# An expert loop of 40 counted rounds, nested as ten groups of four on all five engines

## The chip, the core and the metric

The kernel runs on one core of a Trainium2 chip. A core has five engines with instruction streams of their own: TensorE (PE; its weight loads are listed as PEld), VectorE (DVE), ScalarE (ACT), GpSimd (POOL) and SyncE (SP), which only issues transfers here. Each stream is run by a sequencer, which does register arithmetic, branches and waits on semaphores by itself and hands the other instructions to its engine. Sixteen DMA engines move data. The metric is the time of one execution on the device in microseconds (us); lower is better.

## What is computed

The reference is one step of a decoder layer for a prompt of 256 tokens and 32 sample tokens, all in float32: a combined projection, two kinds of attention, a layer norm, a mixture of experts and a second layer norm. Only the experts matter here. Each of the 288 tokens picks one of four groups and two of its eight experts; each expert is a SwiGLU of 2048 x 512:

```
def hier_moe(u, w_gr, b_gr, w_er, b_er, w_gate, w_up, w_down):
    ...
    for e in range(N_EXPERTS):
        hid = jax.nn.silu(h @ w_gate[e]) * (h @ w_up[e])
        y = y + dense_gate[:, e:e + 1] * (hid @ w_down[e])
```

## The kernel before

The tokens' 576 choices are sorted by expert into blocks of 64 slots (`B`). The number of blocks is known only on the chip: `plan` holds the expert of each block and the number of blocks, and every engine reads that number into a register, `nblocks`. At most 40 blocks (`NBLK`) can occur, so each engine runs a counted loop of 40 rounds (SyncE of 39, from 1), and an If around the body skips the rounds from `nblocks` on. With the inputs that are timed, 25 blocks occur. The rounds of the engines are tied together by semaphores whose thresholds are worked out from the round's number.

A round, engine by engine:
- SyncE (L427 to L432, issue in `put_expert`, L407) reads the block's expert and issues its weights in 12 transfers of 1 MB: four of w_gate, four of w_up, four of w_down. Each waits until TensorE has used the buffer's content of the round before (`moe_used`); there are eight `ring` slots and four `mslot` areas, one buffer for each of the 12. The first expert is loaded ahead of the loop.
- GpSimd (L581 to L586) gathers the next block's 64 rows.
- TensorE (L1158 to L1193) multiplies the rows with w_gate and w_up (L1165), in between adds the block before to its tokens (`combine`, L1147 and L1153), turns the next block's rows (L1117), turns the hidden values (L1183) and multiplies them with w_down (L1190).
- ScalarE (L1454 to L1463) computes the silu, copies the next rows and half of the results.
- VectorE (L2046 to L2068) adds `combine`'s columns up (`add_up`, L2033 to L2039), multiplies (L2053), copies the turned hidden values (L2055), prepares the next spreading and copies the other half of the results.

Ahead of VectorE's loop stand a copy of four columns (L2022) and the load of `nblocks` (L2027). Behind the loop ScalarE loads a function table (L1466) and makes four copies (L1469); TensorE adds the last block up (L1201 and L1212); VectorE waits for ScalarE's copies, then runs L2077, L2078, L2080 and the second layer norm to the end of the kernel.

The loops have this form on every engine, here TensorE's:

```
with pe.Fori(0, NBLK) as i:
    with pe.If(i < nblocks):
        pe.wait_ge(x_copied, i + 1)
```

Of the kernel before, what the change touches and what calls it, by code (L numbers as in the profile page):

```python
# [21 lines left out]
ALU = mybir.AluOpType  # L22
# [17 lines left out]
NL = NG + NE  # L40
B = 64
NBLK = NE + (2 * T) // B - 1
CH = 32
SLOTS = 8
MOE_CHUNKS = 12
# [5 lines left out]
def layer(nc, xT, cT, w_ada, b_adaT, b_g2, w_in, w_o, w_r, b_r, lb_logits, norms, sb_bias,  # L51
          ln1, ln2, cache_k, cache_v, page_table, state, w_gate, w_up, w_down,
          y_p, y_s, k_p, v_p, s_p, k_s, v_s, s_s, u2_rows):
    with ExitStack() as ctx:
# [289 lines left out]
        def _(sp):  # L344
# [52 lines left out]
            def put_expert(e, c, signal):  # L397

                dst = ring[:, c, :] if c < SLOTS else mslot[c - SLOTS]
                if c < 8:  # L400
                    w, q = (w_gate, w_up)[c // 4], c % 4
                    src = w[bass.ds(e, 1)].rearrange("e (p t) n -> p (e t) n", p=P)[:, 4 * q:4 * q + 4, :]
                    dst = dst.rearrange("p (t n) -> p t n", t=4)
                else:
                    q = c - 8
                    src = w_down[bass.ds(e, 1)].rearrange("e f n -> (e f) n")[P * q:P * (q + 1), :]
                sp.dma_start(dst, src).then_inc(signal, 16)  # L407
# [16 lines left out]
            with sp.If(first > 0):  # L424
                for c in range(MOE_CHUNKS):
                    put_expert(first, c, moe_loaded[c])
            with sp.Fori(1, NBLK) as i:  # L427
                with sp.If(i < nblocks):
                    e = sp.value_load(plan[0:1, bass.ds(i, 1)], min_val=0, max_val=NE - 1)
                    for c in range(MOE_CHUNKS):  # L430
                        sp.wait_ge(moe_used, i * MOE_CHUNKS + (c + 1))
                        put_expert(e, c, moe_loaded[c])  # L432

            sp.wait_ge(k_stored, 3 * 16)
            sp.wait_ge(v_stored, 3 * 16)
# [8 lines left out]
        def _(pool):  # L444
# [121 lines left out]
            def gather(n):  # L566
                pool.wait_ge(idx_ready, n)
                pool.sem_inc(wait_carrier, 1)
                nc.gpsimd.indirect_dma_start(out=xg, out_offset=None, in_=u2_rows[:],  # L569
                                             in_offset=bass.IndirectOffsetOnAxis(idx1[:, 0:1], 0),  # L570
                                             bounds_check=T - 1, oob_is_err=False).then_inc(gathered, 16)
# [6 lines left out]
            for q in range(4):  # L578
                pool.dma_start(ln2s[32 * q:32 * q + 32, :, :],
                               ln2[:, 512 * q:512 * (q + 1)].partition_broadcast(32)).then_inc(late_loaded, 16)  # L580
            with pool.Fori(0, NBLK) as i:  # L581
                with pool.If(i < nblocks):
                    pool.wait_ge(gathered, i * 16 + 16)
                    nc.gpsimd.tensor_copy(idx1[:], idxs[:, bass.ds(i + 1, 1)]).then_inc(idx_ready, 1)
                    pool.wait_ge(x_turned, i + 1)
                    gather(i + 2)  # L586

            pool.wait_ge(gathered, nblocks * 16 + 16)

# [1 line left out]
        def _(pe):  # L591
# [521 lines left out]
            def turn_rows(n):  # L1113
                pe.wait_ge(gathered, n * 16)
                pe.sem_inc(wait_carrier, 1)
                for m in range(KC):
                    last = nc.tensor.transpose(ps[:, m // 8, B * (m % 8):B * (m % 8 + 1)], xg[:, P * m:P * (m + 1)],  # L1117
                                               ident[0:B, 0:B])
                last.then_inc(x_turned, 1)

            def spread_columns(values):
                for v in values:
                    for i, (t0, tn) in enumerate(TILES):
                        last = mm(ps[:, 4 + v, t0:t0 + tn], ones[0:tn, :], diag[0:tn, v, i, 0:tn],
                                  start=True, stop=True)
                return last
# [28 lines left out]
                                      tile_position=(B * (q // 2), 32 * q))  # L1155
                    last.then_inc(comb_pe, 1)

            with pe.Fori(0, NBLK) as i:  # L1158
                with pe.If(i < nblocks):
                    pe.wait_ge(x_copied, i + 1)  # L1160
                    for c in range(8):
                        pe.wait_ge(moe_loaded[c], i * 16 + 16)
                        for t in range(4):
                            for s in range(2):
                                last = mm(ps[B * s:B * (s + 1), 2 + c // 4, 0:256], xgT[:, 4 * (c % 4) + t, :],  # L1165
                                          ring[:, c, 512 * t + 256 * s:512 * t + 256 * (s + 1)],
                                          start=(c % 4 == 0 and t == 0), stop=(c % 4 == 3 and t == 3))
                        last.then_inc(moe_used, 1)
                        if c == 0:
                            with pe.If(i > 0):  # L1170
                                combine(i)
                    with pe.If(i < 1):
                        pe.wait_ge(tt_act, 20)
                        pe.wait_ge(xr_dve, 4)
                        pe.wait_ge(diag_ready, 2)
                        spread_columns((0, 1, 2, 3)).then_inc(where_pe, 1)
                    turn_rows(i + 2)
                    pe.wait_ge(hid_dve, i + 2)
                    pe.wait_ge(spread_ready, 1)
                    pe.wait_ge(sum_dve, i * 5 + 6)  # L1180
                    pe.sem_inc(wait_carrier, 1)
                    for cb in range(2):
                        last = nc.tensor.transpose(ps[:, 4, P * cb:P * (cb + 1)], hid[:, P * cb:P * (cb + 1)], ident[:])  # L1183
                    last.then_inc(hT_pe, 1)
                    pe.wait_ge(hT_dve, i + 1)
                    for q in range(4):
                        pe.wait_ge(moe_loaded[8 + q], i * 16 + 16)
                        for nn in range(2):
                            for s in range(2):
                                last = mm(ps[B * s:B * (s + 1), 5 + nn, :], hT[:, q % 2, B * (q // 2):B * (q // 2 + 1)],  # L1190
                                          mslot[q][:, 1024 * s + 512 * nn:1024 * s + 512 * (nn + 1)],
                                          start=(q == 0), stop=(q == 3))
                        last.then_inc(moe_used, 1)  # L1193
            pe.wait_ge(y_act, nblocks * 2 + 2)
            pe.wait_ge(y_dve, nblocks * 2 + 2)
            pe.wait_ge(spread_ready, nblocks + 1)
# [24 lines left out]
        def _(act):  # L1221
# [229 lines left out]
                nc.scalar.copy(xgT, ps[:, 0:2, :].rearrange("p a (m s) -> p (a m) s", s=B)).then_inc(x_copied, 1)  # L1451

            copy_rows(1)
            with act.Fori(0, NBLK) as i:  # L1454
                with act.If(i < nblocks):
                    act.wait_ge(moe_used, i * MOE_CHUNKS + (MOE_CHUNKS + 4))
                    act.wait_ge(hid_dve, i + 1)
                    A(hsil, ps[:, 2, 0:256], ACT.Silu).then_inc(sil_act, 1)  # L1458
                    copy_rows(i + 2)
                    act.wait_ge(moe_used, i * MOE_CHUNKS + 2 * MOE_CHUNKS)  # L1460
                    nc.scalar.copy(yout[:, 512:1024], ps[:, 6, :]).then_inc(y_act, 1)  # L1461
                    act.wait_ge(y_dve, i * 2 + 3)
                    nc.scalar.copy(yout[:, 0:512], ps[:, 5, :]).then_inc(y_act, 1)  # L1463


            nc.scalar.preload_act_table_set("natural_log_exp_and_others")  # L1466
# [36 lines left out]
        def _(dve):  # L1503
# [539 lines left out]
                for j in range(5):  # L2043
                    add_piece(n, j)

            with dve.Fori(0, NBLK) as i:  # L2046
                with dve.If(i < nblocks):
                    with dve.If(i > 0):
                        add_up(i)
                    dve.wait_ge(sil_act, i + 1)  # L2050
                    dve.wait_ge(moe_used, i * MOE_CHUNKS + (MOE_CHUNKS + 8))
                    dve.wait_ge(hT_pe, i + 1)
                    v.tensor_tensor(hid, hsil, ps[:, 3, 0:256], ALU.mult).then_inc(hid_dve, 1)  # L2053
                    dve.wait_ge(hT_pe, i + 2)
                    v.tensor_copy(hT, ps[:, 4, 0:256].rearrange("p (c s) -> p c s", s=P)).then_inc(hT_dve, 1)  # L2055

                    dve.wait_ge(spread_step, i * 2 + 1)
                    v.scalar_tensor_tensor(spread1, where[:, 0, :], slotid[:, 0:1], where[:, 2, :],
                                           ALU.is_equal, ALU.mult)
                    v.scalar_tensor_tensor(spread, where[:, 1, :], slotid[:, 0:1], where[:, 3, :],  # L2060
                                           ALU.is_equal, ALU.mult).then_inc(spread_step, 1)
                    dve.wait_ge(spread_step, i * 2 + 2)
                    v.tensor_scalar(slotid[:, 0:1], slotid[:, 0:1], float(B), None, ALU.add).then_inc(spread_step, 1)
                    v.tensor_tensor(spread, spread, spread1, ALU.add).then_inc(spread_ready, 1)
                    dve.wait_ge(moe_used, i * MOE_CHUNKS + 2 * MOE_CHUNKS)
                    v.tensor_tensor(yg[:, 0:512], ps[:, 5, :], g2p[:, 0:512], ALU.mult).then_inc(y_dve, 1)  # L2066
                    dve.wait_ge(y_act, i * 2 + 3)
                    v.tensor_tensor(yg[:, 512:1024], ps[:, 6, :], g2p[:, 512:1024], ALU.mult).then_inc(y_dve, 1)  # L2068


            dve.wait_ge(g2_act, 3)
# [122 lines left out]
```

## Time and profile before

| | us |
|---|---|
| median of three runs | 1731.6 (1730.43 to 1731.76) |
| the profiled execution, its own time | 1728.13 |
| its span, first to last instruction | 1726.0 |
| PE busy | 1568.4 (91%) |
| DVE busy | 532.8 (31%) |
| ACT busy | 203.7 (12%) |
| POOL busy | 88.4 (5%) |

All times in rows are counted from the start of the span. Busy shares do not count register, branch, semaphore and DMA-issuing instructions; such instructions carry a q behind the engine's name in the views that list them (ACTq, DVEq, SPq, PEldq). In the chain that ended last, time in which an engine waits for nothing that the profile shows is called "issue"; that holds the pauses between sequencer instructions too.

### The profile page before, as it was taken

Reading aid. Unit: us, or ns where it says so; the run is one execution under the profiler, and the core shown is the slowest. Engines: PE = TensorE matmul, PEld = TensorE weight load, DVE = VectorE, ACT = ScalarE, POOL = GpSimd, SP = SyncE. Lnnn points to the kernel's source line nnn. Section 1 sums busy time; section 2 is a strip of 40 time slices with the busy share of each in tenths; the row PEclk is TensorE's granted clock in tenths of the full one; section 3 lists DMA queues with packets and bytes.
Section 4 is the critical chain, followed back from the end, with each engine's and each line's share of the span. In section 5 each row is a group of like instructions: output and inputs, shape, how many; then the busy total and the mean of one; then the engine's idle time right before and its main releaser. Section 6 shows DMA issues by size and latency. Waiting matters only on the chain.

```text
span 1726.0 us, 24825 instructions
## 1 busy us (share of the span) xinstructions
PE 1568.4 (91%) x9617; PEld 896.4 (52%) x9617; DVE 532.8 (31%) x948; ACT 203.7 (12%) x343; POOL 88.4 (5%) x174
## 2 busy tenths in 40 slices
PE   3799999999999998999977999999989889899893
PEld 0256666535777754577745444444435444344351
DVE  0110029611322324422164332323223232232325
ACT  0000010200000013320043000000000000100002
POOL 3000000000111100010001000000000000000000
PEclk8799999999999899899987999999999999999997
DMA  9999988875444363454336999999999999999991
GB/s 362 422 416 400 370 316 318 324 292 209 158 135 153 132 221 121 172 207 153 137 152 243 361 419 409 415 425 424 414 400 418 399 417 415 406 424 419 418 386 61
DMA packets 79394, 537.01 MB, mean 311 GB/s; under 512 B 10385, under 2 KB 10561, under 8 KB 18065
## 3 DMA queue, kind: packets, MB, share of 16 engines
q1 hardware_dynamic: 72146, 507.62, 73.5%
q0 software_dynamic: 6576, 26.35, 4.5%
q10 hardware_dynamic: 624, 2.36, 0.3%
q8 instruction: 35, 0.57, 0.1%
q14 instruction: 13, 0.11, 0.0%
HBM read 533.40 MB, written 11.80 MB: 316 GB/s over the span
## 4 chain that ended last, share of the span: by engine, by line
PE 71%; DMA 17%; DVE 5%; SPq 3%; ACT 2%; issue 2%; ACTq 0%; DVEq 0%
PE ps L616 15%; PE ps L1165 14%; DMA ring<-w_gate 12%; PE ps L1008 7%; PE ps L1190 6%; PE ps L629 6%; PE ps L600 4%; PE ps L1147 3%; SPq L407 3%; DMA ring<-w_ada 3%; DMA arena<-w_in 2%; PE ps L686 2%; PE ps L662 1%; PE ps L1117 1%; DVE arena L2037 1%
## 5 line engine op out<-in xcount | busy, mean ns | idle before, releaser
L1165 PE MATMUL ps<-ring,arena 128*64 128x256 f32 x3200 | 358.8, 383 | 21.2 <-DMA ring<-w_gate 20.0
L1165 PEld LDWEIGHTS ps<-ring,arena 128*64 128x64 f32 x3200 | 227.6, 138 | 167.8 <-DMA ring<-w_gate 33.3
L616 PE MATMUL ps<-arena,ring 128*128 128x288 f32 x1024 | 256.9, 409 | 0.0
L616 PEld LDWEIGHTS ps<-arena,ring 128*128 128x128 f32 x1024 | 191.9, 190 | 69.7 <-issue 18.4
L1190 PE MATMUL ps<-arena 128*64 128x512 f32 x800 | 181.5, 601 | 20.2 <-DVE arena L2055 12.9
L600 PE MATMUL ps<-ring,silu_c 128*32 128x512 f32 x768 | 103.7, 658 | 38.0 <-POOLq L513 19.4
L1008 PE MATMUL ps<-arena,ring 128*128 128x288 f32 x512 | 124.7, 406 | 0.0
L1190 PEld LDWEIGHTS ps<-arena 128*64 128x64 f32 x800 | 54.5, 138 | 131.2 <-issue 93.0
L629 PE MATMUL ps<-ring,arena 128*128 128x512 f32 x256 | 117.0, 605 | 1.3 <-ACT arena L1263 0.7
L1147 PE MATMUL ps<-arena 64*128 64x512 f32 x384 | 104.5, 636 | 12.3 <-DVE arena L2037 10.7
L1008 PEld LDWEIGHTS ps<-arena,ring 128*128 128x128 f32 x512 | 97.2, 190 | 26.8
L2053 DVE TENSOR_TENSOR arena<-arena,ps 128x256 f32<-128x256 f32 x25 | 10.5, 421 | 264.9 <-PE ps L1165 263.1
L629 PEld LDWEIGHTS ps<-ring,arena 128*128 128x128 f32 x256 | 47.4, 193 | 61.1 <-issue 57.9
L1147 PEld LDWEIGHTS ps<-arena 64*128 64x128 f32 x384 | 31.0, 184 | 86.4 <-issue 86.4
L600 PEld LDWEIGHTS ps<-ring,silu_c 128*32 128x32 f32 x768 | 21.1, 114 | 102.0 <-issue 57.6
L2066 DVE TENSOR_TENSOR arena<-ps,arena 128x512 f32<-128x512 f32 x25 | 17.3, 691 | 156.2 <-PE ps L1190 156.2
L2037 DVE TENSOR_TENSOR arena<-arena,ps 128x1024 f32<-128x1024 f32 x48 | 58.6, 1221 | 11.3 <-PE ps L1147 8.5
L569 POOL DMA_INDIRECT arena<-u_rows,idx x26 | 29.8, 1147 | 531.9 <-PE ps L1117 530.1
L1451 ACT COPY arena<-ps 128x1024 f32<-128x1024 f32 x26 | 26.3, 1013 | 197.8 <-PE ps L1117 197.8
L1458 ACT ACTIVATE arena<-ps 128x256 f32<-128x256 f32 x25 | 9.6, 385 | 313.1 <-PE ps L1165 313.1
L1461 ACT COPY arena<-ps 128x512 f32<-128x512 f32 x25 | 14.7, 586 | 188.7 <-PE ps L1190 188.7
L662 PE MATMUL ps<-arena 128*128 128x288 f32 x128 | 33.4, 422 | 2.8 <-DMA arena<-w_in 2.8
(451 smaller groups left out, 1263.0 us busy)
## 6 DMA issues: line engine op xcount, KB each, us to landing
ring<-w_gate SPq DMA_DIRECT2D x100, 1024.0 KB, 23.5
ring<-w_up SPq DMA_DIRECT2D x100, 1024.0 KB, 25.8
arena<-w_down SPq DMA_DIRECT2D x100, 1024.0 KB, 26.4
ring<-w_ada SPq DMA_DIRECT2D x96, 1024.0 KB, 10.6
ring<-w_in SPq DMA_DIRECT2D x52, 1024.0 KB, 6.5
ring<-w_o SPq DMA_DIRECT2D x16, 1024.0 KB, 6.3
ring<-cache_k SPq DMA_DIRECT2D x16, 512.0 KB, 4.4
ring<-cache_v SPq DMA_DIRECT2D x16, 512.0 KB, 4.3
```

The lines of the kernel that those rows point to most:

```text
L407: sp.dma_start(dst, src).then_inc(signal, 16)
L569: nc.gpsimd.indirect_dma_start(out=xg, out_offset=None, in_=u2_rows[:], in_offset=bass.IndirectOffsetOnAxis(idx1[:, 0:1], 0), bounds_check ...
L600: last = mm(ps[32 * j:32 * j + 32, 0, :], silu_c[:, t, :], ring[:, slot, 512 * j:512 * (j + 1)], start=(t == 0), stop=(t == KC - 1))
L616: last = mm(ps[:, bank, 0:T], ring[:, slot, P * t:P * (t + 1)], uT[:, t, :], start=(t == 0), stop=(t == KC - 1))
L629: mm(ps[:, 4 + i, :], uT[:, 4 * (c % 4) + t, t0:t0 + tn], ring[:, slot, 512 * t:512 * (t + 1)], start=(c % 4 == 0 and t == 0), stop=(c % 4 ...
L662: last = mm(ps[:, 4 + i, 0:T], w_first[:, i, P * t:P * (t + 1)], uT[:, t, :], start=(t == 0), stop=(t == KC - 1))
L686: last = mm(ps[:, 4 + c % 4, 0:T], ring[:, n % SLOTS, P * t:P * (t + 1)], uT[:, t, :], start=(t == 0), stop=(t == KC - 1))
L1008: last = mm(ps[:, 4 + m % 4, 0:T], ring[:, n % SLOTS, P * k:P * (k + 1)], mixT[:, k, :], start=(k == 0), stop=(k == KC - 1))
L1147: last = mm(ps[0:tn, ((5, 6), (4, 7))[nn][r], :], spread[rows, t0:t0 + tn], yg[rows, 512 * nn:512 * (nn + 1)], start=True, stop=True, tile ...
L1165: last = mm(ps[B * s:B * (s + 1), 2 + c // 4, 0:256], xgT[:, 4 * (c % 4) + t, :], ring[:, c, 512 * t + 256 * s:512 * t + 256 * (s + 1)], s ...
L1190: last = mm(ps[B * s:B * (s + 1), 5 + nn, :], hT[:, q % 2, B * (q // 2):B * (q // 2 + 1)], mslot[q][:, 1024 * s + 512 * nn:1024 * s + 512 ...
L2037: return v.tensor_tensor(w, w, ps[:, 5:7, :], ALU.add).then_inc(sum_dve, 1)
```

## The change

The counted loop of each engine becomes two: ten groups, and in each four rounds. The body stands in the inner loop, the round's number is outer * 4 + inner, and an If around the inner loop skips a group whose first round has no block. The If around the body stays. SyncE's loop now counts from 0, and an If inside leaves out round 0. The bodies are the same but for their indentation. Cut to its core:

```
+assert NBLK % 4 == 0
...
-            with sp.Fori(1, NBLK) as i:
-                with sp.If(i < nblocks):
-                    e = sp.value_load(plan[0:1, bass.ds(i, 1)], min_val=0, max_val=NE - 1)
...
+            with sp.Fori(0, NBLK // 4) as outer:
+                with sp.If(outer * 4 < nblocks):
+                    with sp.Fori(0, 4) as inner:
+                        i = outer * 4 + inner
+                        with sp.If(i < nblocks):
+                            with sp.If(i > 0):
+                                e = sp.value_load(plan[0:1, bass.ds(i, 1)], min_val=0, max_val=NE - 1)
...
-            with pe.Fori(0, NBLK) as i:
-                with pe.If(i < nblocks):
-                    pe.wait_ge(x_copied, i + 1)
...
+            with pe.Fori(0, NBLK // 4) as outer:
+                with pe.If(outer * 4 < nblocks):
+                    with pe.Fori(0, 4) as inner:
+                        i = outer * 4 + inner
+                        with pe.If(i < nblocks):
+                            pe.wait_ge(x_copied, i + 1)
...
```

The loops of GpSimd, ScalarE and VectorE change as TensorE's does.

## Rows read from the trace of the kernel before

**Rows 1.** Page, chain that ended last: share of the span by engine.
```profile
PE 71%; DMA 17%; DVE 5%; SPq 3%; ACT 2%; issue 2%; ACTq 0%; DVEq 0%
```

**Rows 2.** Windows: stretch, us, busy us of PE, PEld, DVE, ACT, POOL, PEclk, DMA share, GB/s.
```profile
956.00:960.00 4.00, 4.00 (x18) 1.18 (x16) 0.00 (x0) 0.00 (x0) 0.18 (x1) 0.79 0.52 125
964.00:966.00 2.00, 2.00 (x20) 0.63 (x17) 0.57 (x2) 0.53 (x1) 0.00 (x0) 1.00 0.76 283
...
972.00:974.00 2.00, 2.00 (x22) 1.35 (x20) 0.01 (x1) 0.00 (x0) 0.00 (x0) 1.00 0.70 213
...
991.00:1100.00 109.00, 105.28 (x782) 54.12 (x778) 34.72 (x56) 9.71 (x16) 4.21 (x7) 1.00 1.01 415
...
1400.00:1600.00 200.00, 180.48 (x1286) 88.01 (x1284) 56.91 (x96) 16.43 (x25) 9.41 (x14) 1.00 1.01 416
```

**Rows 3.** SyncE's issues (ns min/median/max, first to last start), 963:1110, then 1195:1665.
```profile
L407 SPq DMA_DIRECT2D arena<-w_down x21: 332/333/333, 963.3 to 1107.7; - x21
...
L407 SPq DMA_DIRECT2D arena<-w_down x61: 333/1927/6196, 1194.3 to 1662.1; - x61
```

**Rows 4.** Chain in order of time (start us, us, what): one empty pass of ScalarE.
```profile
1691.91 0.04 ACTq L1454
...
1692.06 0.03 ACTq L1454
...
1692.12 0.05 ACTq L1455
...
1692.29 0.04 ACTq L1454
...
1692.35 0.04 ACTq L1454
```

**Rows 5.** Loop instructions after the last block: ACT, DVE, PE (columns as in rows 3).
```profile
L1454 ACTq ALU_OP  x16: 35/35/35, 1691.8 to 1698.4; - x16
...
L2046 DVEq COMPARE_BRANCH  x16: 50/56/66, 1691.8 to 1699.8; - x16
...
L1158 PEldq COMPARE_BRANCH  x16: 86/218/218, 1689.0 to 1700.2; - x16
```

**Rows 6.** Chain in order of time, behind the loop.
```profile
1698.45 0.04 ACTq L1454
...
1698.52 1.28 ACT L1466
...
1701.70 0.62 ACT arena L1469
...
1702.61 0.70 DVE arena L2077
```

**Rows 7.** Chain in order of time, VectorE's entry into its loop.
```profile
952.29 0.04 DVEq L2046
...
952.37 0.06 DVEq L2047
...
952.47 0.08 DVEq L2048
...
952.80 0.05 DVEq L2051
...
952.89 0.02 DVEq L2052
```

**Rows 8.** TensorE around 1046 to 1050 us: its sequencer's instruction, the array's timeline.
```profile
L1162 PEldq FUSED_REGOPS  x1: 37/37/37, 1046.0 to 1046.0; - x1
...
1049.60 1.90 PE L1165 MATMUL ps<-ring,arena 128*64 128x256 f32 x16
```

**Rows 9.** DMA queues (packets, MB, share of 16 engines), 958:1700, then 880:958.
```profile
q1 hardware_dynamic: 40324, 293.64, 96.1%
q0 software_dynamic: 1842, 4.29, 2.1%
...
q8 instruction: 4, 0.07, 0.4%
```

More of the change, by code:

```diff
@@ L426, in _ @@
                     put_expert(first, c, moe_loaded[c])
-            with sp.Fori(1, NBLK) as i:
-                with sp.If(i < nblocks):
-                    e = sp.value_load(plan[0:1, bass.ds(i, 1)], min_val=0, max_val=NE - 1)
-                    for c in range(MOE_CHUNKS):
-                        sp.wait_ge(moe_used, i * MOE_CHUNKS + (c + 1))
-                        put_expert(e, c, moe_loaded[c])
+            with sp.Fori(0, NBLK // 4) as outer:
[5 more added lines that the diff above has]
+                                e = sp.value_load(plan[0:1, bass.ds(i, 1)], min_val=0, max_val=NE - 1)
+                                for c in range(MOE_CHUNKS):
+                                    sp.wait_ge(moe_used, i * MOE_CHUNKS + (c + 1))
+                                    put_expert(e, c, moe_loaded[c])
             sp.wait_ge(k_stored, 3 * 16)
@@ L580, in _ @@
                                ln2[:, 512 * q:512 * (q + 1)].partition_broadcast(32)).then_inc(late_loaded, 16)
[L581 to L586, printed above, removed]
+            with pool.Fori(0, NBLK // 4) as outer:
+                with pool.If(outer * 4 < nblocks):
+                    with pool.Fori(0, 4) as inner:
+                        i = outer * 4 + inner
+                        with pool.If(i < nblocks):
+                            pool.wait_ge(gathered, i * 16 + 16)
+                            nc.gpsimd.tensor_copy(idx1[:], idxs[:, bass.ds(i + 1, 1)]).then_inc(idx_ready, 1)
+                            pool.wait_ge(x_turned, i + 1)
+                            gather(i + 2)
             pool.wait_ge(gathered, nblocks * 16 + 16)
@@ L1156, in combine @@
                     last.then_inc(comb_pe, 1)
-            with pe.Fori(0, NBLK) as i:
-                with pe.If(i < nblocks):
-                    pe.wait_ge(x_copied, i + 1)
[L1161 to L1193, printed above, removed]
@@ new lines, in _ @@
+            with pe.Fori(0, NBLK // 4) as outer:
+                with pe.If(outer * 4 < nblocks):
+                    with pe.Fori(0, 4) as inner:
+                        i = outer * 4 + inner
+                        with pe.If(i < nblocks):
+                            pe.wait_ge(x_copied, i + 1)
+                            for c in range(8):
+                                pe.wait_ge(moe_loaded[c], i * 16 + 16)
+                                for t in range(4):
+                                    for s in range(2):
+                                        last = mm(ps[B * s:B * (s + 1), 2 + c // 4, 0:256], xgT[:, 4 * (c % 4) + t, :],
+                                                  ring[:, c, 512 * t + 256 * s:512 * t + 256 * (s + 1)],
+                                                  start=(c % 4 == 0 and t == 0), stop=(c % 4 == 3 and t == 3))
+                                last.then_inc(moe_used, 1)
+                                if c == 0:
+                                    with pe.If(i > 0):
+                                        combine(i)
+                            with pe.If(i < 1):
+                                pe.wait_ge(tt_act, 20)
+                                pe.wait_ge(xr_dve, 4)
+                                pe.wait_ge(diag_ready, 2)
+                                spread_columns((0, 1, 2, 3)).then_inc(where_pe, 1)
+                            turn_rows(i + 2)
+                            pe.wait_ge(hid_dve, i + 2)
+                            pe.wait_ge(spread_ready, 1)
+                            pe.wait_ge(sum_dve, i * 5 + 6)
+                            pe.sem_inc(wait_carrier, 1)
+                            for cb in range(2):
+                                last = nc.tensor.transpose(ps[:, 4, P * cb:P * (cb + 1)], hid[:, P * cb:P * (cb + 1)], ident[:])
+                            last.then_inc(hT_pe, 1)
+                            pe.wait_ge(hT_dve, i + 1)
+                            for q in range(4):
+                                pe.wait_ge(moe_loaded[8 + q], i * 16 + 16)
+                                for nn in range(2):
+                                    for s in range(2):
+                                        last = mm(ps[B * s:B * (s + 1), 5 + nn, :], hT[:, q % 2, B * (q // 2):B * (q // 2 + 1)],
+                                                  mslot[q][:, 1024 * s + 512 * nn:1024 * s + 512 * (nn + 1)],
+                                                  start=(q == 0), stop=(q == 3))
+                                last.then_inc(moe_used, 1)
@@ L1453, in _ @@
             copy_rows(1)
[L1454 to L1463, printed above, removed]
+            with act.Fori(0, NBLK // 4) as outer:
+                with act.If(outer * 4 < nblocks):
+                    with act.Fori(0, 4) as inner:
+                        i = outer * 4 + inner
+                        with act.If(i < nblocks):
+                            act.wait_ge(moe_used, i * MOE_CHUNKS + (MOE_CHUNKS + 4))
+                            act.wait_ge(hid_dve, i + 1)
+                            A(hsil, ps[:, 2, 0:256], ACT.Silu).then_inc(sil_act, 1)
+                            copy_rows(i + 2)
+                            act.wait_ge(moe_used, i * MOE_CHUNKS + 2 * MOE_CHUNKS)
+                            nc.scalar.copy(yout[:, 512:1024], ps[:, 6, :]).then_inc(y_act, 1)
+                            act.wait_ge(y_dve, i * 2 + 3)
+                            nc.scalar.copy(yout[:, 0:512], ps[:, 5, :]).then_inc(y_act, 1)
             nc.scalar.preload_act_table_set("natural_log_exp_and_others")
@@ L2044, in add_up @@
                     add_piece(n, j)
[L2046 to L2068, printed above, removed]
@@ new lines, in _ @@
+            with dve.Fori(0, NBLK // 4) as outer:
+                with dve.If(outer * 4 < nblocks):
+                    with dve.Fori(0, 4) as inner:
+                        i = outer * 4 + inner
+                        with dve.If(i < nblocks):
+                            with dve.If(i > 0):
+                                add_up(i)
+                            dve.wait_ge(sil_act, i + 1)
+                            dve.wait_ge(moe_used, i * MOE_CHUNKS + (MOE_CHUNKS + 8))
+                            dve.wait_ge(hT_pe, i + 1)
+                            v.tensor_tensor(hid, hsil, ps[:, 3, 0:256], ALU.mult).then_inc(hid_dve, 1)
+                            dve.wait_ge(hT_pe, i + 2)
+                            v.tensor_copy(hT, ps[:, 4, 0:256].rearrange("p (c s) -> p c s", s=P)).then_inc(hT_dve, 1)
+                            dve.wait_ge(spread_step, i * 2 + 1)
+                            v.scalar_tensor_tensor(spread1, where[:, 0, :], slotid[:, 0:1], where[:, 2, :],
+                                                   ALU.is_equal, ALU.mult)
+                            v.scalar_tensor_tensor(spread, where[:, 1, :], slotid[:, 0:1], where[:, 3, :],
+                                                   ALU.is_equal, ALU.mult).then_inc(spread_step, 1)
+                            dve.wait_ge(spread_step, i * 2 + 2)
+                            v.tensor_scalar(slotid[:, 0:1], slotid[:, 0:1], float(B), None, ALU.add).then_inc(spread_step, 1)
+                            v.tensor_tensor(spread, spread, spread1, ALU.add).then_inc(spread_ready, 1)
+                            dve.wait_ge(moe_used, i * MOE_CHUNKS + 2 * MOE_CHUNKS)
+                            v.tensor_tensor(yg[:, 0:512], ps[:, 5, :], g2p[:, 0:512], ALU.mult).then_inc(y_dve, 1)
+                            dve.wait_ge(y_act, i * 2 + 3)
+                            v.tensor_tensor(yg[:, 512:1024], ps[:, 6, :], g2p[:, 512:1024], ALU.mult).then_inc(y_dve, 1)
```

## The prediction

> **What bounds the kernel now.** I read the chain that ended last first: TensorE and the DMA carry most of it, and a small share is called "issue", time in which an engine waits for nothing [rows 1]. The expert loop fills the second half of the span. It runs 25 rounds here, one for each block of tokens, and its counter goes on to 40 all the same. The stretches of the loop by windows [rows 2] come next: from 991 us on the DMA engines are full (share 1.01), while at 956 to 960 and 964 to 966 us, in the first rounds, they are not (0.52 and 0.76). So the length of the loop is the bytes of 25 experts over the transfer rate, plus whatever the DMA lost before it was full. SyncE's issues say the same [rows 3]: early an issue takes 0.333 us, later 1.9 us and up to 6.2 us, because the issue itself is held up; later issues can start late at no cost.
>
> Then I read the end of the loop, which the change is about. The chain goes through ScalarE's empty rounds: a loop branch at 1691.91 us, then one pass every 0.44 us without any work in it [rows 4]. There are 15 of them; ScalarE's increments run from 1691.8 to 1698.4 us [rows 5]. Behind them stand a table load, four copies and VectorE's L2077 at 1702.61 us, and from there VectorE is the chain to the end of the span at 1726.0 us [rows 6]. VectorE and TensorE do the same 15 empty passes in 8.0 and 11.2 us [rows 5], but VectorE's last branch at 1699.8 us is in front of the copies' end at 1702.32 us [rows 6], and what TensorE delivers then is first read by the third VectorE instruction of that chain, L2080.
>
> **The end, part by part.** One empty pass of ScalarE is four sequencer instructions [rows 4]: from the loop's branch back to the copy of the counter 0.15 us, copy to the If 0.06, If to the increment 0.17, increment to the branch 0.06; together 0.44. The last branch falls through in 0.07 us to the table load [rows 6]. From the loop branch at 1691.91 to the table load at 1698.52 us the old end takes 6.61 us.
>
> The new one follows from the same prices. 25 rounds are six full groups and one round of the seventh, so three empty rounds stay, and three groups are skipped. Each empty inner round has the old four instructions and one more that forms outer*4+inner, which I price like the increment, 0.06. The sum for the inner rest: 0.15 back, three times 0.35 (0.06 + 0.06 + 0.17 + 0.06), twice 0.15 between them, 0.07 to fall out: 1.57 us. Outer increment and branch back: 0.06 + 0.15 = 0.21. Three skipped groups at 0.35 (copy, times four, If, increment), twice 0.15, once 0.07: 1.42. Together 3.20 us, so 3.41 us less. If the round's number takes two instructions, 0.18 comes on top (3.2 saved); if neither the product nor the sum needs one of its own, 6 x 0.06 = 0.36 goes (3.8 saved). I take 3.4, since the program before shows one register instruction for each such value.
>
> Does something else come late there? VectorE's passes cost 8.0/15 = 0.53 us and TensorE's 11.2/15 = 0.75 [rows 5]. Six passes with one instruction of some 0.1 us more each, and one outer step, take at most about 4.2 and 5.8 us, so they leave the loop at about 1695.9 and 1694.7 us, while ScalarE's copies would end at 1702.32 - 3.41 = 1698.9. TensorE's first products would stand two microseconds further ahead of their reader than now. So ScalarE still decides, and the full 3.4 us move the end of the span.
>
> The trace prices an If with its branch by what follows it, 0.17 us on ScalarE when it is taken [rows 4]. The Trainium skill (Advanced Engine Details and Errata, Control Flow Timing) states about 108 ns for a compare-and-branch; by it, 17 branches fewer (30 against 13) would save an estimated 1.8 us and not 3.4. The rows do not agree with it, as a pass costs 0.44 us and not 0.22.
>
> **The start of the loop.** On entry every engine has five more instructions: the outer counter's copy, the product, the outer If, the inner start value and the round's number. Four engines have time for that: they enter and then wait for data. VectorE has not. In round 0 the chain runs through its register instructions into L2053, which TensorE's second half of the round waits for. There a move takes 0.08 us, an If that is not taken 0.10, a register operation 0.09 [rows 7]: 2 x 0.08 + 0.10 + 2 x 0.09 = 0.44 us. This lies in front of the down products whose end frees the buffers for the next transfers, and the DMA half idles at just that place, 956 to 960 us [rows 2]. A full DMA cannot catch that up later. I take 0.44; the lower bound is 0 (an idle time that the transfers behind it fill up), the upper 0.65, if two more instructions are needed.
>
> **Within the loop.** Each round gets one register instruction per engine (on SyncE also the If for round 0), and each fourth round an inner exit and an outer step, about one empty pass (0.44 to 0.75 us by engine). What hides it: TensorE's sequencer is ahead of its array. In round 4 it stands at L1162, ready for the next round, at 1046.0 us, and the array begins that round's products at 1049.60 [rows 8]: 3.6 us of cover against less than 1. ScalarE, VectorE and GpSimd wait for TensorE at the top of each round. SyncE's two instructions more come between the last issue of one round and the first of the next, where the DMA has a queue. I cost all this at nothing; without the cover it is the second rival. Below nothing it cannot go, since no instruction leaves a working round.
>
> **Sum.** -3.41 + 0.44 = -2.97 us. Against the profiled execution's own time of 1728.13 us (span 1726.0) that is 1725.2. The median of the runs, 1731.6, lies 3.5 us above that execution, so I carry the difference over: 1728.6 us, 0.17% less. What a measurement of this kernel tells from no change is about 0.2%, 3.5 us, and the forecast lies just inside.
>
> **Rivals.**
> *The saving without its price.* The entry cost is filled up, or the empty passes are cheaper (3.8). For it: at 972 to 974 us the early DMA has spare time again (share 0.70) [rows 2], so a delay ahead of it may overlap with that. Against it: the idle time at 956 to 960 us is a plain wait for the step that is delayed. It gives 3.4 to 3.8 us less: 1728.0, on the edge of 0.2%. Chance 25%.
>
> *SyncE's bookkeeping becomes the bound; slower.* Its place is the gap between the last w_down issue of one round and the first w_gate issue of the next. At VectorE's prices two instructions more are 0.2 us per round, and an outer step of about 0.5 us in four rounds adds 0.12: 0.32 us x 24 = 7.7 us, less the 3.0: 4.7 us slower, 1736.3. It decides if the DMA runs dry at each such place, as at 964 to 966 us (share 0.76); from 3.0/24 = 0.125 us per round the gain is gone. Against it: the share of 1.01 from 991 us on and the held-up issues later [rows 2, 3]. Chance 7%.
>
> *Branches that fetch code.* In the loop before, the DMA queues from 958 to 1700 us carry the expert weights and the gathered rows alone, and no packet of an instruction queue, though all five engines branch back in it; ahead of it four such packets take 0.4% of 16 engines x 78 us, 1.25 us each [rows 9]. If the two nested back edges no longer lay in code that is at hand, ScalarE's inner exit and three group steps would pay 4 x 1.25 = 5.0 us: 2.0 us slower, 1733.6. The Trainium skill (Runtime: NRT & Kernel Launch, Instruction fetch mechanics) has the rule behind it: a taken branch to a target outside the resident blocks stalls for a fetch. The trace so far shows no such fetch in 40 rounds, and the bodies grow by a handful of instructions. Chance 4%.
>
> Some drift of the loop's transfer rate, by 2 us or more in the bad direction, gets 4%.
>
> **How the numbers follow.** Forecast 60% (1728.6), first rival 25%, SyncE 7%, code 4%, drift 4%. The bounds of the two terms (3.2 to 3.8 saved, 0 to 0.65 paid) give 1727.8 to 1729.1; the loop's transfers and the spread of the runs before (1730.43 to 1731.76) add about 1 us on the low side and 2 on the high one: 1727.0 to 1731.0. Faster by over 0.2% (below 1728.1): most of the first rival and the low edge of the forecast, 28%. Slower by over 0.2%: SyncE and part of the drift, 10%. Within 0.2%: 62%.
>
> **What would show it.** Right: ScalarE's time from the last round's loop branch to the table load falls from 6.61 to about 3.2 us; the increments of the inner loop are 28 on each engine and of the outer loop 10; VectorE's L2053 of round 0 is some 0.4 us later against L2022; the DMA share from 991 us on is still full and the rounds as long as before; from L2077 to the end it is 23.4 us again. Wrong: longer rounds with a DMA that is not full, packets of an instruction queue between the rounds, or a wait of L2077 for TensorE.

## The result, and the profile after

The changed kernel takes 1726.14 us (median of 20 runs, 1718.18 to 1731.38), the kernel before 1730.34 us (20 runs, 1720.72 to 1732.15). The ratio is 0.9974 with a 95% interval of 0.9962 to 0.9986, so 4.2 us less, and by the interval between 2.4 and 6.6 us. The forecast was 1728.6 us, a ratio of 0.9983, in a range of 1727.0 to 1731.0: the time lies 0.9 us below the range, and by 0.26% it fell by more than the 0.2% within which it was thought most likely to stay (the interval, 0.14 to 0.38%, holds both).

The chain in order of time, behind the last block, in the changed kernel (start us, us, what). ScalarE's inner loop is L1467 with its If L1469, its outer loop L1465 with its If L1466:

```profile
1694.49 0.06 ACTq L1467
...
1694.66 0.04 ACTq L1467
...
1694.72 0.05 ACTq L1469
...
1694.95 0.05 ACTq L1467
...
1695.91 0.04 ACTq L1465
...
1696.21 0.05 ACTq L1466
...
1697.33 0.04 ACTq L1465
...
1697.40 1.28 ACT L1480
```

From the last round's loop branch (1694.49) to the table load (1697.40) ScalarE takes 2.91 us, against 6.61 before [rows 4, 6]. An empty inner pass runs from branch to branch in 0.46 us (1694.49 to 1694.95; the next two take 0.45 and 0.44), against 0.44 before: the instruction more that the forecast saw is not there. The reason is in the counts of the inner loop's instructions over the whole kernel (line, engine, operation, count, ns, first to last start):

```profile
L1467 ACTq FUSED_REGOPS  x28: 32/38/43, 929.5 to 1695.6; - x28
L1467 ACTq ALU_OP  x28: 35/35/35, 965.3 to 1695.8; - x28
...
L1467 ACTq MOVE  x7: 29/29/29, 929.4 to 1665.3; - x7
```

There are 28 inner rounds in seven groups, as forecast, and the copy of the counter is gone from them: one register instruction (FUSED_REGOPS) of 38 ns makes outer*4+inner in the place where the counter was only copied. The same is so in the outer loop, where one FUSED_REGOPS per group (10 in all) stands for the copy and the product.

Two profiles of each kernel show where the time went (the second ones were taken with the experiments). VectorE's timeline of before, first profile (start us, us, engine, line, operation, shapes; in brackets the engine's idle time before it and what ended it):

```profile
949.82 1.36 DVE L2022 COPY arena<-ps 128x1152 f32<-128x1152 f32 x1 [20.90 <-PE ps L1124]
952.96 0.42 DVE L2053 TENSOR_TENSOR arena<-arena,ps 128x256 f32<-128x256 f32 x1 [1.78 <-issue]
...
1691.12 0.69 DVE L2066 TENSOR_TENSOR arena<-ps,arena 128x512 f32<-128x512 f32 x1 [5.78 <-PE ps L1190]
```

VectorE's timeline of the changed kernel, first profile; its L2036, L2070, L2083 and L2094 are L2022, L2053, L2066 and L2077 of before:

```profile
950.69 1.36 DVE L2036 COPY arena<-ps 128x1152 f32<-128x1152 f32 x1 [20.80 <-PE ps L1132]
954.06 0.42 DVE L2070 TENSOR_TENSOR arena<-arena,ps 128x256 f32<-128x256 f32 x1 [2.02 <-issue]
...
1693.69 0.69 DVE L2083 TENSOR_TENSOR arena<-ps,arena 128x512 f32<-128x512 f32 x1 [5.78 <-PE ps L1201]
...
1701.50 0.69 DVE L2094 TENSOR_TENSOR arena<-arena,bg 128x512 f32<-128x512 f32 x1 [6.50 <-ACT arena L1483]
```

| stretch, us (differences of these starts) | before | changed |
|---|---|---|
| start to L2022 | 949.8, 949.6 | 950.7, 951.9 |
| L2022 to the first L2053 (entry) | 3.14, 3.14 | 3.37, 3.38 |
| first L2053 to the last L2066 (loop) | 738.2, 739.3 | 739.6, 738.3 |
| last L2066 to L2077 (leaving the loop) | 11.49, 11.49 | 7.81, 7.81 |
| L2077 to the end of the span | 23.4, 23.4 | 23.4, 23.4 |
| span | 1726.0, 1727.0 | 1724.9, 1724.8 |

Leaving the loop is 3.68 us shorter and the entry 0.23 us longer, to 0.01 us in both pairs. The loop and the stages ahead of it differ between two profiles of the same kernel by up to 1.3 us. So the profiled spans are 1.1 us apart in the first pair and 2.2 in the second, and neither is a measure of the change.

### The profile page after: what moved, and what is told of

Its sections match the earlier page's. It is cut to its first block, busy times and chain, and to the rows that moved or that the text cites. A ratio compares the mean times of both kernels' runs of the same rounds, so it can differ in the third digit from the quotient of the medians.

```text
span 1724.9 us, 24849 instructions
## 1 busy us (share of the span) xinstructions
PE 1574.4 (91%) x9617; PEld 899.4 (52%) x9617; DVE 532.6 (31%) x948; ACT 203.5 (12%) x343; POOL 88.1 (5%) x174
## 4 chain that ended last, share of the span: by engine, by line
PE 72%; DMA 17%; DVE 5%; SPq 3%; ACT 2%; issue 2%; DVEq 0%; ACTq 0%
PE ps L624 15%; PE ps L1176 14%; DMA ring<-w_gate 13%; PE ps L1016 7%; PE ps L637 6%; PE ps L1201 6%; PE ps L608 4%; PE ps L1155 3%; DMA ring<-w_ada 3%; SPq L408 2%; DMA arena<-w_in 2%; PE ps L694 2%; PE ps L670 2%; DVE arena L2051 1%; PE ps L1125 1%
## 5 line engine op out<-in xcount | busy, mean ns | idle before, releaser
L1176 PE MATMUL ps<-ring,arena 128*64 128x256 f32 x3200 | 363.0, 386 | 20.6 <-DMA ring<-w_gate 19.1
L2070 DVE TENSOR_TENSOR arena<-arena,ps 128x256 f32<-128x256 f32 x25 | 10.5, 421 | 265.1 <-PE ps L1176 263.1
L2083 DVE TENSOR_TENSOR arena<-ps,arena 128x512 f32<-128x512 f32 x25 | 17.3, 691 | 153.5 <-PE ps L1201 153.5
L2051 DVE TENSOR_TENSOR arena<-arena,ps 128x1024 f32<-128x1024 f32 x48 | 58.6, 1221 | 11.4 <-PE ps L1155 8.5
## 6 DMA issues: line engine op xcount, KB each, us to landing
ring<-w_gate SPq DMA_DIRECT2D x100, 1024.0 KB, 23.4
```

Source lines behind the costliest of these rows:

```text
L2051: return v.tensor_tensor(w, w, ps[:, 5:7, :], ALU.add).then_inc(sum_dve, 1)
```

## The experiments

**ScalarE alone.** Only ScalarE's loop is nested; the other engines keep the counted one.

```diff
-            with act.Fori(0, NBLK) as i:
-                with act.If(i < nblocks):
+            with act.Fori(0, NBLK // 4) as outer:
+                with act.If(outer * 4 < nblocks):
+                    with act.Fori(0, 4) as inner:
+                        i = outer * 4 + inner
+                        with act.If(i < nblocks):
```

> The groups of four on ScalarE alone; the other four engines keep the counted loop. Read from the start of VectorE's L2066 of the last round, which is the same event in every version: before the change L2077 starts 11.5 us after it, with the change 7.8 us. Theory (the engine that leaves its loop last among those that are read sets the end, and each leaves in passes of its own price): ScalarE goes from its last loop branch to the table load in about 2.9 us, but VectorE leaves its loop only 8.8 us after L2066 and TensorE's first columns are there only at about 11.7 us, so L2077 starts at about 9.2 us, L2080 waits for TensorE, and the end comes only 1.2 us earlier than before. Rival (ScalarE's passes are the whole of it): L2077 at 7.8 us and 3.7 us saved, as in the full change.

Its timeline behind the last block; L2069, L2080 and L2083 are L2066, L2077 and L2080 of before:

```profile
1693.49 0.69 DVE L2069 TENSOR_TENSOR arena<-ps,arena 128x512 f32<-128x512 f32 x1 [5.78 <-PE ps L1190]
...
1697.20 1.28 ACT L1469 ACT_TABLE_LOAD   x1 [2.40 <-issue]
1698.49 2.50 ACT L1472 COPY arena<-arena 32x512 f32<-32x512 f32 x4
1702.59 0.69 DVE L2080 TENSOR_TENSOR arena<-arena,bg 128x512 f32<-128x512 f32 x1 [7.79 <-issue]
...
1703.22 1.93 PE L1201 MATMUL ps<-arena 64*32 64x512 f32 x8 [9.78 <-issue]
...
1705.28 0.69 DVE L2083 TENSOR_TENSOR arena<-ps,bg 128x512 f32<-128x512 f32 x1 [1.28 <-PE ps L1201]
```

ScalarE has finished its copies at 1700.99 us, and VectorE still turns empty rounds: L2077 starts 9.10 us after L2066, its idle time now ended by "issue", VectorE's own instructions. Then L2080 waits 1.28 us for TensorE's first columns, 11.79 us after L2066. From L2066 to the end of the span (1727.5) it is 34.0 us, 0.9 less than before and not 3.7. The rival falls: the last engine to leave its loop decides, and each leaves at its own pace.

**Three engines.** The nested loop on ScalarE, VectorE and TensorE, in the form above; SyncE and GpSimd count to 40.

> The groups of four on ScalarE, VectorE and TensorE; SyncE and GpSimd keep the counted loop. Theory (only engines that are waited for behind the loop matter): the end is that of the full change, 31.2 us from the last L2066 and L2077 at 7.8 us, against 34.9 and 11.5 before. Rival (SyncE's or GpSimd's empty passes count too): the end lies between the two.

```profile
1691.83 0.69 DVE L2075 TENSOR_TENSOR arena<-ps,arena 128x512 f32<-128x512 f32 x1 [5.78 <-PE ps L1193]
...
1699.63 0.69 DVE L2086 TENSOR_TENSOR arena<-arena,bg 128x512 f32<-128x512 f32 x1 [6.50 <-ACT arena L1475]
```

In VectorE's timeline L2077 (here L2086) follows L2066 after 7.80 us, and the end (1723.1) after 31.3, as in the changed kernel: all of its gain behind the loop. The empty passes of SyncE and GpSimd cost nothing here.

**Counting to the number of blocks.** No group and no If around the body; the loop's end is the register itself (at least 9 blocks always occur). ScalarE's loop; the others change alike:

```diff
-            with act.Fori(0, NBLK) as i:
-                with act.If(i < nblocks):
+            with act.Fori(0, nblocks) as i:
```

> All five engines count to the number of blocks itself, which is at least 9 here; no If around the body, no group, no empty pass. Theory: ScalarE's table load follows its last copy directly, about 1.35 us after the start of L2066, the copies end at 3.9, L2077 starts at about 5.2 us (11.5 before, 7.8 with the groups), and from there the end is as long as before: 6.3 us less than before, 2.6 less than with the groups; VectorE enters the loop 0.1 us sooner than before since one If is gone. Rival (something else is late there, TensorE's columns or VectorE): L2077 or L2080 waits for TensorE and less than 5 us are saved.

1722.72 us (12 runs) against 1729.52 us (29 runs of the kernel before): ratio 0.9962, 0.9943 to 0.9982. Timed again beside the next version: 1723.16 us (10 runs) against 1730.01, ratio 0.9961, 0.9943 to 0.9978. Its timeline, with L2061, L2072 and L2075 for L2066, L2077 and L2080:

```profile
1693.39 0.69 DVE L2061 TENSOR_TENSOR arena<-ps,arena 128x512 f32<-128x512 f32 x1 [5.78 <-PE ps L1187]
...
1694.72 1.28 ACT L1462 ACT_TABLE_LOAD   x1
...
1695.15 1.06 PE L1198 MATMUL ps<-arena 64*32 64x512 f32 x8 [1.81 <-DVE arena L2063]
1696.01 2.50 ACT L1465 COPY arena<-arena 32x512 f32<-32x512 f32 x4
...
1698.81 0.69 DVE L2072 TENSOR_TENSOR arena<-arena,bg 128x512 f32<-128x512 f32 x1 [4.11 <-ACT arena L1465]
...
1700.26 0.69 DVE L2075 TENSOR_TENSOR arena<-ps,bg 128x512 f32<-128x512 f32 x1
```

The table load follows the last copy at once, L2077 starts 5.42 us after L2066 (5.2 expected), and no wait for TensorE takes its place. The saving of 6.1 us (11.49 less 5.42) is ScalarE's old end of 6.61 us less the 0.5 us of it that ran beside its last copy: before, the loop's branch at 1691.91 us came that much ahead of the copy's end. The entry is 3.04 us, 0.10 under before, as one If is gone.

**The entry, lengthened.** The changed kernel with 40 small instructions of VectorE ahead of its loop, each waited for.

```diff
+            for _ in range(40):
+                link(v.memset(omean[:, 0:1], 0.0))
             with dve.Fori(0, NBLK // 4) as outer:
```

> The changed kernel with 40 small VectorE instructions, each waited for, between its load of the block count and its loop: about 40 x 0.25 us = 10 us, an estimate from VectorE's one-column instructions of the second layer norm. Theory (a delay of VectorE's entry stands in front of the down products of round 0 while the DMA idles, and a full DMA later cannot make up for it): nearly all of the delay comes out at the end, 9 us or more over the changed kernel. Rival (the transfers behind it fill the time up): less than half of it, under 5 us.

```profile
947.90 1.36 DVE L2036 COPY arena<-ps 128x1152 f32<-128x1152 f32 x1 [20.82 <-PE ps L1132]
950.34 4.94 DVE L2061 MEMSET omean<- 128x1 f32 x40 [1.08 <-issue]
956.69 0.42 DVE L2072 TENSOR_TENSOR arena<-arena,ps 128x256 f32<-128x256 f32 x1 [1.41 <-issue]
...
1695.91 0.69 DVE L2085 TENSOR_TENSOR arena<-ps,arena 128x512 f32<-128x512 f32 x1 [5.78 <-PE ps L1201]
```

The delay came out at about half of what was meant: the entry in VectorE's timeline is 8.79 us, 5.42 more than in the changed kernel. The loop behind it takes 739.2 us, within the 737.6 to 740.8 us that it takes in the twelve profiles, so it is not shorter by anything like the delay. The time is 1731.15 us (10 runs), 5.0 above the changed kernel's median; the ratio to the kernel before is 1.0026 (1.0005 to 1.0048) against 0.9974 (0.9962 to 0.9986), at least 3.3 us apart by the intervals. Where it goes is in the DMA share of the 40 us from the start of the copy L2022, here L2036 (windows: stretch, us, busy us by engine, PEclk, DMA share, GB/s), with the delay:

```profile
947.90:987.90 40.00, 30.61 (x207) 14.85 (x208) 13.04 (x57) 2.57 (x4) 1.18 (x2) 0.83 0.77 295
```

and here in the changed kernel:

```profile
950.69:990.69 40.00, 35.51 (x241) 17.10 (x243) 12.68 (x22) 3.58 (x5) 2.33 (x3) 0.91 0.90 353
```

The missing 0.13 of 40 us is 5.2 us in which the DMA engines were idle, close to the delay of 5.42 us.

**SyncE, lengthened in each round.** The changed kernel with 16 semaphore increments more ahead of each load of the expert's number.

```diff
                             with sp.If(i > 0):
+                                for _ in range(16):
+                                    sp.sem_inc(wait_carrier, 1)
                                 e = sp.value_load(plan[0:1, bass.ds(i, 1)], min_val=0, max_val=NE - 1)
```

> The changed kernel with 16 semaphore increments more on SyncE in each round from 1 on, between the last w_down issue of a round and the first w_gate issue of the next: about 16 x 0.07 = 1.1 us per round. Theory (the DMA has a queue of transfers there, so SyncE's bookkeeping is hidden): within 1 us of the changed kernel. Rival (SyncE's bookkeeping is on the path of each round): 24 x 1.1 = 26 us slower; and by the same rule the change itself would have paid several us within the loop.

```profile
L435 SPq EVENT_SEMAPHORE  x384: 17/17/17, 922.1 to 1639.9; - x192
```

All 384 are there (24 rounds of 16). They lengthen the step from SyncE's If to the load of the expert's number from 0.09 to 1.03 us, so 0.94 us in a round and some 22 us in all (1.1 and 26 were meant). The time is 1726.83 us (10 runs), ratio 0.9978 (0.9957 to 1.0), within 0.7 us of the changed kernel's median; the loop in its profile takes 738.7 us. Of the rival's some 22 us nothing is to be seen. SyncE's bookkeeping is hidden, this lengthening and with it the change's, which is smaller: from the end of a round's last w_down issue to the start of the next w_gate issue it is 1.34 to 1.40 us before in all rounds but the first, 1.43 in the changed kernel (1.85 at a group's edge) and 2.39 here.

**Both kernels once more.** No edit.

> The kernel before, profiled once more. Open is whether the loop's longer time in the changed kernel's profile (from the first L2053 to the last L2066 739.6 us against 738.2) is the change or scatter. Theory (bookkeeping within the loop is hidden): a second profile of before lies anywhere between 738 and 740.5 us, as the four profiles of the variants do. Rival (1.5 us of the bookkeeping is exposed): again 738.2 within 0.3 us.

> The changed kernel, profiled once more. From the start of the last L2066 to the end of the span again 31.2 us, from L2022 to the first L2053 again 3.37 us, to 0.05 us, as sequencer work is the same each time. Theory (bookkeeping within the loop is hidden): the loop between them anywhere between 738 and 740.5 us. Rival (1.5 us exposed): 739.6 within 0.3 us.

VectorE's timeline of before, second profile:

```profile
949.61 1.36 DVE L2022 COPY arena<-ps 128x1152 f32<-128x1152 f32 x1 [20.95 <-PE ps L1124]
952.75 0.42 DVE L2053 TENSOR_TENSOR arena<-arena,ps 128x256 f32<-128x256 f32 x1 [1.78 <-issue]
...
1692.02 0.69 DVE L2066 TENSOR_TENSOR arena<-ps,arena 128x512 f32<-128x512 f32 x1 [5.78 <-PE ps L1190]
```

The loop of before is 739.3 us this time and that of the changed kernel 738.3, the other way round than in the first pair. The 1.5 us by which the first pair differed is scatter. In all twelve profiles the loop takes 737.6 to 740.8 us; the three with the counted loop on VectorE have a mean of 739.1 and the five with the nested one of 739.0, so a cost of the bookkeeping much above 1 us would show.

**The entry, shortened.** To the version that counts to the number of blocks comes an earlier load of that number: VectorE makes it before it waits for TensorE's four columns, and not between them and the loop.

```diff
             v.memset(sum_s, 0.0)
+            dve.wait_ge(plan_ready, 1)
+            nblocks = dve.value_load(plan[0:1, NB1:NB1 + 1], min_val=0, max_val=NBLK)
             dve.wait_ge(where_pe, 1)
...
-            dve.wait_ge(plan_ready, 1)
             dve.wait_ge(spread_ready, 1)
-            nblocks = dve.value_load(plan[0:1, NB1:NB1 + 1], min_val=0, max_val=NBLK)
```

> As the version that counts to the number of blocks, and VectorE loads that number before it waits for TensorE's four columns and not after. Before, VectorE spends 0.9 us on the load between L2022 and its loop, on the path of round 0. Theory (what VectorE spends there comes out at the end in full): from L2022 to the first L2053 3.04 us become about 2.1, and the kernel is another 0.9 us faster than with the loop bound alone, about 7 us faster than before. Rival (an entry saved is filled up by the idle DMA or by TensorE): the stretch gets shorter and the rest of the loop longer by as much.

> The version with the loop bound and the early load once more. Open is whether the 1.0 us that VectorE's entry lost came out at the end, as the first profile had the shorter entry and the longest loop of all (740.8 us). Theory (it comes out in full): the loop again anywhere in 738 to 741 us, and the median 6 to 8 us below the kernel before, 0.9 us or more below the loop bound alone. Rival (the time is filled up): the loop again at 740 us or more, and the median no lower than with the loop bound alone.

> The version with the loop bound alone, timed beside the one with the early load in the same rounds. Theory: about 6.2 us below the kernel before and 1 us above the version with the early load; its loop 738 to 740.5 us. Rival (the early load brings nothing): the two within 0.3 us.

```profile
947.92 1.36 DVE L2020 COPY arena<-ps 128x1152 f32<-128x1152 f32 x1 [20.95 <-PE ps L1122]
949.97 0.42 DVE L2048 TENSOR_TENSOR arena<-arena,ps 128x256 f32<-128x256 f32 x1 [0.69 <-DVE arena L2020]
...
1687.53 0.69 DVE L2061 TENSOR_TENSOR arena<-ps,arena 128x512 f32<-128x512 f32 x1 [5.78 <-PE ps L1187]
```

In both profiles the entry is 2.05 us, 1.0 less than with the loop bound alone. The loop was 740.8 us in the first and 737.6 in the second (above; 738 to 741 expected), so the first one's length was no filling up. The two differ in TensorE's granted clock. These are the 6 us from the first L2048 on, first and second profile:

```profile
953.48:959.48 6.00, 4.82 (x12) 1.54 (x14) 2.22 (x6) 0.10 (x1) 0.99 (x1) 0.50 0.93 360
...
949.97:955.97 6.00, 4.83 (x24) 1.76 (x26) 2.22 (x6) 0.10 (x1) 0.99 (x1) 1.00 1.01 373
```

At the lower of its two levels (0.50, 1.2 GHz) TensorE does 12 matmuls there, at the higher one (1.00, 2.4 GHz) 24. That half a clock over these 6 us is 3 us, about the difference of the loops, is an estimate; no run isolates it. The times are 1718.49 us (6 runs, ratio 0.9931, 0.9904 to 0.9957), then 1721.63 us (12 runs, 0.9955, 0.9940 to 0.9970), beside 1722.72 and 1723.16 us for the loop bound alone, whose loop in its second profile takes 739.1 us. That is lower both times, but the intervals overlap. The lengthened entry shows such a step paid in the other direction; that the early load brings its 1.0 us to the end stays unproved by these times. Its medians are the lowest that were run.

## Why the prediction was wrong, step by step

*The end of the loop: right in mechanism, one term too small.* ScalarE's empty passes did set the end, three rounds and three groups are left of them, VectorE (last branch at 1697.8 us) and TensorE (1696.4 us) leave in front of the copies' end at 1701.2 us, and L2077 still waits for ScalarE. The step that failed is "each empty inner round has the old four instructions and one more that forms outer*4+inner": the sum takes the place of the counter's copy, and in a skipped group the product does ("copy, times four, If, increment"). 3.20 us were forecast for the stretch, 2.91 measured, so 3.70 saved there and not 3.41; the upper bound of 3.8 held that case.

*A page's price.* By the branches alone (the Trainium skill, Advanced Engine Details and Errata, Control Flow Timing: about 108 ns for a compare-and-branch) an estimated 1.8 us would have been saved. The trace does not agree: 3.68 us were, since a pass is four instructions with pauses, 0.44 us, and not two branches.

*The entry: right in mechanism, one term too large.* 0.44 us were forecast, 0.23 measured, for the same reason: three instructions more and not five, as product and sum again take the place of copies. That such a delay is paid about in full is shown by the lengthened entry, with 5.42 us; the 0.23 us themselves are too small to be seen behind the loop.

*The loop: right.* Nothing of the added bookkeeping shows in the rounds beyond their scatter, and the DMA share from 991 to 1100 and from 1400 to 1600 us is 1.01 again. Instruction fetches did not come either. The DMA queues of the changed kernel from 959 to 1700 us are again these two:

```profile
q1 hardware_dynamic: 40323, 293.64, 96.3%
q0 software_dynamic: 1842, 4.29, 2.1%
```

By the rule for taken branches outside the resident blocks (the Trainium skill, Runtime: NRT & Kernel Launch, Instruction fetch mechanics) the targets of the nested back edges were then inside them. The trace agrees in so far as it shows no fetch in the loop.

*The sum and the base: here the time was missed.* With the measured terms the sum is -3.68 + 0.23 = -3.45 us and not -2.97, on the edge of 0.2%. The larger part of the miss is the step "I carry the difference over" with its range from "the spread of the runs before". Three runs within 1.3 us were taken for the kernel's spread. Twenty runs of it span 11.4 us, and their median is 1730.34, 1.3 us below the one that was built on. Of the 2.5 us between 1728.6 and 1726.14, 1.3 are the base, 0.5 the two terms, and the remaining 0.7 lies within the interval of the ratio. The range of 1727.0 to 1731.0 took in the bounds of the terms and too little of the spread of the runs.

*The rivals.* The first, at 25%, was half true: the passes were cheaper, and its 3.4 to 3.8 us hold the measured sum of 3.45, but the entry was paid and not filled up. SyncE's bookkeeping, the fetches and a drift of the loop did not come.

## What to carry to other kernels

An empty round of a counted loop is a chain of sequencer instructions that each engine pays at its own price (0.44 us on ScalarE, 0.53 on VectorE and 0.75 on TensorE here); where several engines leave the loop and then wait for each other, shorten it on all that are waited for, and a loop that ends at the register's value has no empty rounds at all. Here 0.94 us of bookkeeping more in each round on SyncE did not show, as the DMA had a queue, while 5.42 us on VectorE's way into the loop, where the DMA ran dry, came out about in full. A change of 3 us is read from stretches between the same events in two profiles: those of sequencer work alone were 0.01 us apart in repeats here, the loop of 739 us up to 3 us. An absolute time needs the spread of many runs, not of three.

## What the runs showed of the hardware that was not expected

The 20 runs of each of the two kernels spread over 11.4 and 13.2 us, and the difference that could be read lies ahead of the experts. Two profiles of the version that counts to the number of blocks have spans of 1722.2 and 1714.3 us, and their L2022 starts at 951.21 and 943.33 us: all of the 7.9 us between them is there by then. The windows of both show the same work up to 690 us, and then another granted clock of TensorE. The longer run:

```profile
680.00:690.00 10.00, 4.73 (x18) 2.37 (x17) 5.72 (x13) 5.95 (x13) 0.00 (x0) 0.80 0.27 105
690.00:700.00 10.00, 8.85 (x20) 4.67 (x20) 4.17 (x8) 3.26 (x7) 0.00 (x0) 0.50 0.01 2
700.00:710.00 10.00, 10.00 (x28) 4.98 (x26) 4.12 (x9) 2.40 (x5) 0.00 (x0) 0.85 0.00 0
```

The shorter run:

```profile
680.00:690.00 10.00, 4.73 (x18) 2.36 (x17) 5.74 (x13) 5.95 (x13) 0.00 (x0) 0.78 0.32 105
690.00:700.00 10.00, 8.85 (x28) 4.70 (x28) 4.65 (x9) 3.26 (x7) 0.00 (x0) 0.87 0.01 2
700.00:710.00 10.00, 10.00 (x81) 6.26 (x83) 5.61 (x11) 6.06 (x19) 0.00 (x0) 1.00 0.13 41
```

After a stretch in which TensorE worked 4.7 of 10 us, one run has it at the lower of its two levels, 1.2 GHz (0.50), for the next 10 us, the other at 0.87; the one does 20 matmuls there, the other 28, and 28 against 81 in the next. Over the changed kernel's 20 runs the mean clock goes the same way: 0.970 in the run of 1718.18 us, 0.956 in that of 1731.38 us. Over the three rows the granted shares of the shorter run are 5.0 us of full clock more. Matched instruction by instruction, the shorter run is level with the other at 681 us (0.02 us behind), 4.8 us ahead at 707 us, 6.4 at 757 us and 7.9 at 952 us, so about 60% of the difference comes from this one place. What decides for the one level or the other was not tried.
